# Latent-attention queries packed into three projection chunks, with their own rope table

### What is the reference?

```python
# D_MODEL 1024, SEQ 2048, 4 latent heads, 64 plain + 32 rotated columns per head
cq = rmsnorm(cq, mla_q_norm)                       # rank 384
q = (cq @ mla_w_uq).reshape(B, S, 4, 96)
q_nope, q_rope = jnp.split(q, [64], axis=-1)
q_rope = apply_rope(q_rope, cos_r, sin_r)          # halves of 16: [x1 c - x2 s, x2 c + x1 s]
ckv = rmsnorm(ckv, mla_kv_norm)                    # rank 256
kv = (ckv @ mla_w_ukv).reshape(B, S, 4, 64 + 128)
k_nope, mv = jnp.split(kv, [64], axis=-1)
kr = apply_rope(kr, cos_r, sin_r)                  # one, shared by the 4 heads
qm, km = concat(q_nope, q_rope), concat(k_nope, kr)
om = causal_block_attention(qm, km, mv, 96 ** -0.5, ...)
```

### What does the change do?

The weights of the four latent query heads are laid out anew on the host. Two chunks of 128 columns hold the plain rows of two heads each; a third holds the 32 rotated rows of all four heads, in the order 1, 3, 0, 2. The first two are copied by ScalarE in 64-row halves. The third is rotated once over 128 rows, and four sums of 32 rows put the results into the four query tiles. The rows of `qm` that are no longer written are set to zero once. A rope table in this layout, `tabr`, is made for each tile of tokens by four copies of 32 rows out of the table `tab`; the shared key, whose rows are now repeated four times, is rotated with it too. Four bf16 output buffers (`bt`) are gone; the end of attention takes its buffers from the six tiles of probabilities (`pt`).

```diff
--- before.py
+++ after.py
@@ -553,7 +553,7 @@
         accrm = Rot([tile("ar1", [128, 512], F32R)])
         posb, posR = tile("posb", [128, 512], I32)
         sqt = Rot([tile(f"sq{i}", [128, 512], F32) for i in range(2)])
-        btmp = Rot([tile(f"bt{i}", [128, 512], BF16) for i in range(4)])
+        tabr, tabrR = tile("tabr", [128, 2, 512], BF16)
 
         PSALL = es.enter_context(nc.psum_tensor("psall", [128, 4096], F32))
         PS = [PSALL[:, i * 512:(i + 1) * 512] for i in range(8)]
@@ -707,6 +707,7 @@
             transfer(HR[2][4:6], qmR)
             transfer(HR[2][6:8], WMR[2:3])
             transfer(act0R, kstR + vstR + uMR)
+            G.op("pool", "memset", 1800.0, w=qmR, ap=qmB[:], constant=0.0)
             G.op("pool", "memset", 1000.0, w=vstR, ap=vst[:, :, :, 128:129], constant=1.0)
 
         def mixer_rest():
@@ -767,6 +768,9 @@
                 TS(y[:], y[:], -PI_C, PI_C, ALU.max, ALU.min, r=[yR], w=[yR])
                 kw = dict(scale=sgn_sb) if si else {}
                 ACTI(tab[:, si, :], y[:], AF.Sin, [yR, colcR], [tabR], **kw)
+            for q in range(4):
+                src = slice(q // 2 * 64, q // 2 * 64 + 32)
+                COPY(tabr[q * 32:q * 32 + 32, :, :], tab[src, :, :], [tabR], [tabrR], rate=3.84)
 
         def parts(s, n=2):
 
@@ -954,15 +958,13 @@
 
         swap = [(i + 16) % 32 for i in range(32)]
 
-        def rope(bk, dsts, rot=slice(0, 128), keep=None, plain=None):
+        def rope(bk, dsts, tables=None):
+            C, S, tR = tables or (tC, tS, tabR)
             other, otherR = mtmp.next()
-            G.op("dve", "stream_shuffle", 620.0, r=[PR[bk]], w=[otherR], out=other[rot, :], in_=PS[bk][rot, :], mask=swap)
+            G.op("dve", "stream_shuffle", 620.0, r=[PR[bk]], w=[otherR], out=other[:], in_=PS[bk], mask=swap)
             t1, t1R = mtmp.next()
-            TT(t1[rot, :], tC[rot, :], PS[bk][rot, :], ALU.mult, [PR[bk], tabR], [t1R])
-            TT(other[rot, :], tS[rot, :], other[rot, :], ALU.mult, [otherR, tabR], [otherR])
-            if keep is not None:
-                dst, dstR = plain
-                ACTI(dst, PS[bk][keep, :], AF.Identity, [PR[bk]], dstR, ps=True)
+            TT(t1[:], C, PS[bk], ALU.mult, [PR[bk], tR], [t1R])
+            TT(other[:], S, other[:], ALU.mult, [otherR, tR], [otherR])
             for rows, fn in dsts:
                 dst, dstR, shape = fn(rows)
                 a, c = t1[rows, :], other[rows, :]
@@ -971,6 +973,7 @@
                 TT(dst, a, c, ALU.add, [t1R, otherR], dstR)
 
         LO, HI, FULL = slice(0, 64), slice(64, 128), slice(0, 128)
+        mla = (tabr[:, 0, :], tabr[:, 1, :], tabrR)
 
         def win(j):
             return wm.load(w_in[j], s_in[j], ("in", j))
@@ -1002,7 +1005,7 @@
                             for i, (ap, rR) in enumerate(raws[a:]):
                                 STT(lat[a + i], ap, gsm[:, 1 + a + i:2 + a + i], rs[:], ALU.mult, ALU.mult, [rR, gsmR, rsR], [latR[a + i]])
                     else:
-                        rope(bk, [(HI, lambda rows: (kst[rows, 4, :], [kstR[4]], False)), (LO, lambda rows: (kst[rows, 5, :], [kstR[5]], False))])
+                        rope(bk, [(HI, lambda rows: (kst[rows, 4, :], [kstR[4]], False)), (LO, lambda rows: (kst[rows, 5, :], [kstR[5]], False))], mla)
                         COPY(kst[HI, 6, :], kst[HI, 4, :], [kstR[4]], [kstR[6]], rate=3.84)
                         COPY(kst[LO, 7, :], kst[LO, 5, :], [kstR[5]], [kstR[7]], rate=3.84)
             for g in range(2):
@@ -1022,14 +1025,17 @@
                     for k in range(NK):
                         MM(bk, PS[bk][:, 0:256], uM[k][:, blk * 128:(blk + 1) * 128], wv(buf)[:, k, :], k == 0, k == NK - 1, [res, uMR[k]])
                     vevac(bk, 256, 2 * g, blk, [vstR[g]])
-            buf, res = wm.load(w_uq[0], s_uq[0], ("uq", 0), cols=1536)
-            uq = buf[:, 0:1536].rearrange("p (k n) -> p k n", k=3)
-            for h in range(4):
+            buf, res = wm.load(w_uq[0], s_uq[0], ("uq", 0), cols=1152)
+            uq = buf[:, 0:1152].rearrange("p (k n) -> p k n", k=3)
+            for c in range(3):
                 bk = pjb.next()
                 for j in range(3):
-                    MM(bk, PS[bk], uq[:, j, h * 128:(h + 1) * 128], lat[j], j == 0, j == 2, [res, latR[j]])
-                keep, rot = (LO, HI) if h % 2 == 0 else (HI, LO)
-                rope(bk, [(rot, lambda rows: (qm[h][rows, :], [qmR[h]], False))], rot, keep, (qm[h][keep, :], [qmR[h]]))
+                    MM(bk, PS[bk], uq[:, j, c * 128:(c + 1) * 128], lat[j], j == 0, j == 2, [res, latR[j]])
+                if c < 2:
+                    ACTI(qm[2 * c][LO, :], PS[bk][LO, :], AF.Identity, [PR[bk]], [qmR[2 * c]], ps=True)
+                    ACTI(qm[2 * c + 1][HI, :], PS[bk][HI, :], AF.Identity, [PR[bk]], [qmR[2 * c + 1]], ps=True)
+                else:
+                    rope(bk, [(slice(32 * q, 32 * q + 32), lambda rows, h=h: (qm[h][rows, :], [qmR[h]], False)) for q, h in enumerate((1, 3, 0, 2))], mla)
             buf, res = wm.load(w_uq[1], s_uq[1], ("uq", 1), cols=1536)
             ukv = buf[:, 0:1536].rearrange("p (k n) -> p k n", k=2)
             for pr in range(2):
@@ -1134,8 +1140,8 @@
             ACTI(orr[:], orr[:], AF.Ln, [orrR], [orrR])
             ACTI(orr[:], orr[:], AF.Exp, [orrR], [orrR], scale=-0.5)
             for h in range(8):
-                ob, obR = btmp.next()
-                o3 = ob[:].rearrange("p (q d) -> p q d", q=4)
+                ob, obR = ptiles.next()
+                o3 = ob.rearrange("p (q d) -> p q d", q=4)
                 if h < 4:
                     TT(o3, onat[:, h, :, :], orr[:, h * 4:h * 4 + 4].unsqueeze(2).broadcast_to([128, 4, 128]), ALU.mult, [uMR[2 * h], uMR[2 * h + 1], orrR], [obR])
                     g = gsm[:, 0:1]
@@ -1341,7 +1347,7 @@
     dq, dk, dv = w_in[:, 0:512][:, qcols], w_in[:, 512:1024][:, qcols], w_in[:, 1024:1536]
     cq, ckv, kr = w_in[:, 1536:1920], w_in[:, 1920:2176], w_in[:, 2176:2208]
     krp = np.zeros((D, 128), np.float32)
-    for off in (0, 64):
+    for off in (0, 32, 64, 96):
         krp[:, off:off + 16] = kr[:, 0:16]
         krp[:, off + 16:off + 32] = kr[:, 16:32]
     cols = [cq, ckv, krp]
@@ -1349,13 +1355,8 @@
         cols += [dq[:, g * 256:(g + 1) * 256], dk[:, g * 256:(g + 1) * 256], dv[:, g * 256:(g + 1) * 256]]
     w_in_p = tiles(np.concatenate(cols, axis=1))
     wuq = f(inputs["mla_w_uq"][0]).reshape(384, 4, 96)
-    uqp = np.zeros((384, 4, 128), np.float32)
-    for h in range(4):
-        nope, x1, x2 = (0, 64, 80) if h % 2 == 0 else (64, 0, 16)
-        uqp[:, h, nope:nope + 64] = wuq[:, h, 0:64]
-        uqp[:, h, x1:x1 + 16] = wuq[:, h, 64:80]
-        uqp[:, h, x2:x2 + 16] = wuq[:, h, 80:96]
-    uqp = f(uqp.reshape(3, 128, 512).transpose(1, 0, 2).reshape(128, 1536))
+    uqp = np.concatenate([wuq[:, :, 0:64].reshape(384, 256), wuq[:, (1, 3, 0, 2), 64:96].reshape(384, 128)], axis=1)
+    uqp = np.concatenate([uqp.reshape(3, 128, 384).transpose(1, 0, 2).reshape(128, 1152), np.zeros((128, 384), np.float32)], axis=1)
     wukv = f(inputs["mla_w_ukv"][0]).reshape(256, 4, 192)
     ukvp = np.concatenate([wukv[:, :, 0:64].reshape(256, 256), wukv[:, :, 64:192].reshape(256, 512)], axis=1)
     ukvp = f(ukvp.reshape(2, 128, 768).transpose(1, 0, 2).reshape(128, 1536))
```

### What does the profiler show before the change?

How to read it: one execution, slowest core, us unless ns; L and a number is a source line. 1 busy time by engine, 2 the same in 40 slices (tenths; PEclk the granted TensorE clock), 3 DMA queues, 4 the chain that set the end, 5 groups by cost and what they waited for, 6 DMA issues and landing times.

```text
span 2766.3 us, 39446 instructions; the slowest of 8 cores (2755.5 to 2766.3 us)
## 1 busy us (share of the span) xinstructions
PE 2659.4 (96%) x15361; PEld 1344.7 (49%) x15663; DVE 1539.0 (56%) x3013; ACT 1180.5 (43%) x1963; POOL 576.4 (21%) x543
## 2 busy tenths in 40 slices
PE   4999999999999999999999999999999999999998
PEld 2444444445545555454544444545445545555443
DVE  3543267777667454843535876655745367343543
ACT  3411035444653565354743333445346534455421
POOL 1010110153250322204015024031140150230100
PEclk9999999999999999999999999999999999999999
DMA  9578769989976978785554745646455455445453
GB/s 199 132 148 166 181 159 264 262 269 250 261 256 173 226 227 263 214 193 168 194 162 162 240 145 185 208 140 234 159 164 180 157 173 177 137 145 172 125 187 114
DMA packets 151386, 523.63 MB, mean 189 GB/s; under 512 B 15776, under 2 KB 32544, under 8 KB 140448
## 3 DMA queue, kind: packets, MB, share of 16 engines
q1 hardware_dynamic: 132768, 455.75, 50.1%
q0 software_dynamic: 18432, 65.35, 14.9%
HBM read 479.10 MB, written 103.07 MB: 210 GB/s over the span
## 4 chain that ended last, share of the span: by engine, by line
PE 82%; DVE 8%; POOL 4%; ACT 2%; DMA 2%; issue 2%; DVEq 0%; ACTq 0%; POOLq 0%; SPq 0%
PE psall L387 82%; DVE mt L387 3%; POOL ac L387 2%; POOL sq L387 2%; DMA wf<-w_gu 1%; DVE h L387 1%; DVE ft L387 1%; ACT pt L387 1%; DVE mix L387 1%; DVE qm L387 1%; DVE lat L387 0%; DMA wf<-s_dn 0%; DVE actv L387 0%; DVE nt L387 0%; POOL ar L387 0%
## 5 line engine op out<-in xcount | busy, mean ns | idle before, releaser
L387 PE MATMUL psall<-uF,wf 128*128 128x512 bf16 x5226 | 1395.8, 380 | 15.7 <-DVE ft L387 4.1
L387 PEld LDWEIGHTS psall<-uF,wf 128*128 128x128 bf16 x5376 | 511.3, 98 | 520.6 <-issue 18.6
L387 ACT ACTIVATE pt<-psall 128x512 bf16<-128x512 f32 (+3 forms) x896 | 484.0, 561 | 442.7 <-PE psall L387 435.2
L387 PE MATMUL psall<-actv,wf 128*128 128x512 bf16 x2395 | 604.0, 380 | 6.7 <-DMA wf<-s_dn 3.9
L387 DVE SCALAR_TENSOR_TENSOR ft<-ft,psall 128x512 f32<-128x512 f32 x352 | 239.9, 685 | 377.9 <-ACT ft L387 377.2
L387 ACT ACTIVATE ft<-psall 128x512 f32<-128x512 f32 x352 | 208.8, 596 | 451.5 <-PE psall L387 444.2
L387 PEld LDWEIGHTS psall<-actv,wf 128*128 128x128 bf16 x2464 | 234.8, 98 | 253.2 <-DMA wf<-s_dn 5.2
L387 PE MATMUL psall<-mix,pt 128*128 128x129 bf16 x3264 | 331.8, 222 | 9.3 <-ACT pt L387 3.3
L387 PEld LDWEIGHTS psall<-mix,pt 128*128 128x128 bf16 x3264 | 249.0, 98 | 187.5 <-ACT pt L387 12.3
L387 DVE SCALAR_TENSOR_TENSOR h<-psall,SC,h 128x512 f32<-128x512 f32 x184 | 137.6, 749 | 305.2 <-PE psall L387 301.2
L387 DVE TENSOR_TENSOR actv<-ft,psall 128x512 bf16<-128x512 f32 x308 | 210.5, 684 | 146.9 <-PE psall L387 145.3
(11 more groups left out here) (132 smaller groups left out, 2098.5 us busy)
## 6 DMA issues: line engine op xcount, KB each, us to landing
wf<-s_gu SPq DMA_DIRECT2D x286, 512.0 KB, 4.7
wf<-s_dn SPq DMA_DIRECT2D x108, 512.0 KB, 4.7
wm<-s_in SPq DMA_DIRECT2D x63, 512.0 KB, 4.8
wf<-s_dn SPq DMA_DIRECT2D x54, 384.0 KB, 4.5
h<-s_h SPq DMA_DIRECT2D x16, 1024.0 KB, 8.4
outT<-h SPq DMA_DIRECT2D x16, 1024.0 KB, 4.9
s_h<-h SPq DMA_DIRECT2D x14, 1024.0 KB, 11.3
wf<-s_out SPq DMA_DIRECT2D x28, 512.0 KB, 4.0
```

Source lines behind the costliest of these rows:

```text
L387: ins = getattr(eng, o.fn)(**o.kw)
```

### How fast was the old version?

| | |
|---|---|
| lowest timed run | 2767.3 us |
| profiled execution, its own time | 2768.15 us |
| its span, slowest core (all eight: 2755.5 to 2766.3) | 2766.3 us |
| PE busy | 2659.4 us, 96% |
| VectorE (DVE) busy | 1539.0 us, 56% |
| ScalarE (ACT) busy | 1180.5 us, 43% |
| GpSimd (POOL) busy | 576.4 us, 21% |
| granted TensorE clock, die 0 and die 1 | 0.995, 0.995 |

### Did it help?

Change in run time: -0.48%.

The ratio of the time after to the time before is 0.9952, with a 95% interval of 0.9936 to 0.9968: 13 us faster (9 to 18, of about 2770). The change takes about half a per cent, where 0.3% was forecast. The profiled execution took 2758.31 us, and the lowest of six runs 2755.93 us, against 2767.3 us before. Three of the six runs after were disturbed (the four cores of one die at a granted clock of 0.935 to 0.984, against 0.995), and no comparison here uses them.

The account below looks back on a forecast made before the run. The prediction took the kernel as bound by TensorE, busy 2659.4 of 2766.3 us. About 5.5 us of matmuls and 3 us of waits, 8.5 us, came off 2767.3 us: 2759 us, range 2744 to 2776.

Parts of the forecast that it names:

- no change beyond 2%: Whole kernel time: faster by over 2% was given chance 0.02, within 2% 0.96, slower by over 2% 0.02.
- The 24 matmuls are worth 5.5 us: Query stage: three matmuls less per tile of tokens, 24 in all at about 0.27 us, worth 5 to 6.5 us.
- Nearly all of VectorE's relief is off the path; 3 us of waits go: VectorE ends 10 to 40 us lighter, nearly all off the path; only about 3 us of TensorE waits go.
- These matmuls waited for the copies: TensorE's matmuls were said to wait 3.7 us for ScalarE's four copies; most of this should go.
- Two banks are free of a second reader: ScalarE keeps its four copies, but two banks lose their second reader, removing most of 3.7 us of waits.
- The estimates of VectorE's work: Rotations of 91.5 us go; some 40 us of operations and 13 to 42 us of table copies come back.
- The way to a slower time: Rebuilt schedule puts table copies, the single rotation or shared output buffers before matmuls: 2 us a tile, about 2778 us.
- The other term, 3 us: TensorE's waits for ScalarE's copies, 3.7 us before, were to shrink by 3 us.

### Why was the prediction right on the time, and wrong on how it comes about?

The forecast was 2759 us with a range of 2744 to 2776, and no change beyond 2%. The kernel took 2755.9 to 2758.3 us in its undisturbed runs, half a per cent less than before. That it lies in the range says little, since the time before, 2767.3 us, lies in it too. What failed is the account behind it: 8.5 us off were forecast, 13 measured (9 to 18), and they come about in another way. A stage is below the time from the first query matmul of a tile of tokens to the end of its last value matmul, on one core; there are eight.

**The main cause.** The gain is the 24 matmuls less together with the three of four rotations less, and the matmuls pay only where the rotations are gone. With the order of before kept, making 24 query matmuls short (8 columns instead of 512) changed nothing (ratio 0.9999, 0.9990 to 1.0008); making nine VectorE operations of the rotations short in each tile gave 8 us (0.9971); both gave 14 us (0.9948, 0.9934 to 0.9961), as much as the whole change (0.9952) within the intervals. A bank of a query head went back to TensorE only after VectorE's shuffle and product and, behind these, ScalarE's copy. The value matmuls of the same stage wanted these banks. So the stage's length was set by that chain of readers, and not by TensorE's work in it: the eight stages took 131.5 us before, 131.5 with the matmuls short, 125.1 with the rotations short and 120.7 with both.

**"The 24 matmuls are worth 5.5 us."** This term was priced right, but it was not on the path by itself, and the prediction named no condition for it. Taken out alone, they made TensorE's wait for the banks grow from 3.7 to 7.6 us, by nearly what they saved (4.6 us). On an engine that is 97% busy a matmul can still be free, where a chain on other engines ends last in its stage. After the change the term holds: with 24 matmuls put back, the eight stages grew from 98.65 to 103.83 us.

**"Nearly all of VectorE's relief is off the path; 3 us of waits go."** Wrong, and the term too small: the relief alone was worth 8 us (5 to 12), 6.4 of them in the stages. I read off-path from VectorE's 56% over the whole span, where I should have asked what holds a PSUM bank in this stage. The 3.7 us in the row of waits were a lower bound: a row of a matmul is 0.38 us long where the next can start after 0.22, so up to some 0.16 us of each gap between matmuls count as busy. With the rotations short and all matmuls in place, TensorE's busy time inside the stages fell by 2.1 us, besides the 4.3 us by which its idle time fell.

**"These matmuls waited for the copies."** The row was that of the value matmuls, which read the latent rows as weights (`psall<-wm,lat`), and not of the query matmuls (`psall<-lat,wm`), which waited for nothing. Had I seen that, the chain would have been plain: the waiting comes after the queries, on the banks that they leave.

**"Two banks are free of a second reader."** Right that a bank is held by its second reader. With only the wait of ScalarE's copies for VectorE's reads taken away, in all four heads, the kernel before gained 5 us (0.9983, 0.9972 to 0.9993), and its stages 4.3; I gave 3 to two banks. The other 2.1 us of the 6.4 came only with the rotations short: that much was the length of VectorE's own work, which I had put off the path.

**The estimates of VectorE's work** held: 24 us less on a core with full records, of the 10 to 40 forecast, with the table copies at 0.45 us each, 14.3 us in all, at the low end of 13 to 42.

**The way to a slower time** (table copies, one rotation for four heads, shared output buffers) did not show. The buffers alone were neutral (0.9996, 0.9983 to 1.0008). The table copies and the new order together cost nothing that can be seen: the kernel with both edits in the old order, and without table copies, differs from the change by 1 us, with some 6 us of noise either way.

What stays open: with both edits the eight stages fell by 10.8 us and the whole by 14 (11 to 18), so up to 7 us may lie outside them, or nearly nothing, and no run says which.

It was luck that the matmul term came in at all: its 5.5 us depended on the relief of VectorE that the prediction called off the path, and with that relief they came (6 us more than with the rotations alone, 4.4 in the stages). The other term, 3 us, fell short by about 5, and this is the difference between 8.5 and 13 us. Beside 2767 us both are small, which is why the time came out near.

### What carries over to other kernels?

Before a matmul less is counted as time on a TensorE-bound kernel, look at who frees the PSUM banks in that stage: if the next matmuls wait for a reader of the bank, shortening the matmuls only lengthens the wait, and the reader's chain has to be cut first. Where two engines read different 64-row halves of a bank, let them read side by side instead of one behind the other; here that alone gave 5 us (2 to 8). And compare the counts of matmuls and weight loads before using TensorE's busy time: a page short of records seems to show an engine that works less.

### What did the runs show of the hardware that I had not expected?

Sums over 32 rows took 697 ns and over 64 rows 735 ns, products that read PSUM 684 ns over 64 rows and 676 over 128: VectorE's time here goes by columns and hardly by rows, so four heads packed in one rotation cost about as much as one head alone. The product that reads only SBUF took 677 to 692 ns over 128 rows where GpSimd did nothing beside it, and 0.93 to 3.13 us in six of the seven cases where GpSimd was at work; no run changed that alone. ScalarE and VectorE read the two halves of one PSUM bank at the same time without either read growing longer (0.59 and 0.68 us, as before).
